# Grouped-query attention taken by pairs of heads, one of each key group, with their scores in the two row halves of the tensor engine's array

## The edit

The grouped-query units come in an order of pairs: head p with head p + 4, which use different key heads. The projected queries are stored with the heads interleaved, so that one transpose of 128 columns brings both heads of a pair, one in partitions 0 to 63 and the other in 64 to 127; the keys of both key heads are transposed once, likewise. The two score matmuls of a pair then read the two halves of the partitions. The order is by pairs too: two scores, two products with the values, two transposes of probabilities on the tensor engine, with a "mod" step at every odd turn; on ScalarE two copies of transposes, then two exponentials. The banks stay as they are.

```diff
@@ -326,7 +327,11 @@
 
         lo, hi = (0, 1, 2, 3), (4, 5, 6, 7)
 
-        def attn_units(l):
+        PAIRED = GH // GKV
+
+        def attn_units(l, kind):
+            if kind == "gqa":
+                return [(p + PAIRED * v, t) for p in range(PAIRED) for t in range(QT[l]) for v in range(GKV)]
             return [(h, t) for h in range(H) for t in range(QT[l])]
 
         def plan_layer(l):
@@ -372,7 +377,7 @@
                 for i, step in attn_order(l, kind):
                     if step == "head":
                         bank.plan((l, kind, "qT", i), (0, 1))
-                        if kind == "mla" or i % 4 == 0:
+                        if kind == "mla" or i == 0:
                             bank.plan((l, kind, "kT", i), (0, 1))
                     elif step == "mod":
                         bank.plan((l, "mod", i), (0, 1))
@@ -405,13 +410,28 @@
 
 
 
-            U = attn_units(l)
+            U = attn_units(l, kind)
             yield 0, "head"
+            if kind == "gqa":
+                mods, n = iter(MODS[l]), len(U)
+                for j in range(n // 2 + 2):
+                    if (j + 1) % QT[l] == 0 and 2 * j + 2 < n:
+                        yield (j + 1) // QT[l], "head"
+                    if j % 2 == 1 and 2 * j < n:
+                        for m in itertools.islice(mods, 1):
+                            yield m, "mod"
+                    if 2 * j < n and not scores_last:
+                        yield from ((2 * j + v, "s") for v in range(2))
+                    if j >= 2 and not scores_last:
+                        yield from ((2 * j - 4 + v, "pv") for v in range(2))
+                    if 1 <= j <= n // 2:
+                        yield from ((2 * j - 2 + v, "pT") for v in range(2))
+                    if 2 * j < n and scores_last:
+                        yield from ((2 * j + v, "s") for v in range(2))
+                return
             for i in range(len(U) + 3):
                 if i + 1 < len(U) and U[i + 1][1] == 0:
                     yield U[i + 1][0], "head"
-                if kind == "gqa" and i % QT[l] == 1 and i // QT[l] < len(MODS[l]):
-                    yield MODS[l][i // QT[l]], "mod"
                 if i < len(U) and not scores_last:
                     yield i, "s"
                 if 2 <= i <= len(U) + 1:
@@ -631,20 +651,24 @@
                     for t in range(T):
                         branch(1, hf, t)
 
-                U = attn_units(l)
                 for kind in ("gqa", "mla"):
+                    U = attn_units(l, kind)
                     pe.wait_ge(s["nrm"], 1 if kind == "gqa" else 3)
                     d = QK if kind == "mla" else GD
-                    kslot = (lambda h: h % 2) if kind == "mla" else (lambda h: h // 4)
                     for i, step in attn_order(l, kind):
                         if step == "head":
                             if kind == "mla":
-                                q_of, k_of = (lambda t, h: q_tm[:, t, h, :]), (lambda t, h: kfull[:, t, h, :])
-                            else:
-                                q_of, k_of = (lambda t, h: gq[:, t, h * GD:(h + 1) * GD]), (lambda t, h: gkv[:, t, (h // 4) * GD:(h // 4 + 1) * GD])
-                            transposes((l, kind, "qT", i), [(q_of(t, i), t * P) for t in range(T)])
-                            if kind == "mla" or i % 4 == 0:
-                                transposes((l, kind, "kT", i), [(k_of(t, i), t * P) for t in range(NT)])
+                                transposes((l, kind, "qT", i), [(q_tm[:, t, i, :], t * P) for t in range(T)])
+                                transposes((l, kind, "kT", i), [(kfull[:, t, i, :], t * P) for t in range(NT)])
+                                continue
+                            key = (l, kind, "qT", i)
+                            bank.wait_free(pe, key)
+                            for t in range(T):
+                                both = gq[:, t, i * GKV * GD:(i + 1) * GKV * GD]
+                                mm = pe.transpose(pb(key)[:, t * P:(t + 1) * P], both, ident)
+                            bank.filled(mm, key)
+                            if i == 0:
+                                transposes((l, kind, "kT", i), [(gkv[:, t, 0:GKV * GD], t * P) for t in range(NT)])
                             continue
                         if step == "mod":
                             modulation(i, l)
@@ -653,10 +677,11 @@
                         k0, k1 = keys_of[t]
                         n = k1 - k0
                         if step == "s":
-                            bank.wait_read(pe, (l, kind, "qT", h))
-                            bank.wait_read(pe, (l, kind, "kT", h if kind == "mla" else h // 4 * 4))
-                            product((l, kind, "s", i), [headT[0:d, h % 2, 0, t * P:(t + 1) * P]],
-                                    [headT[0:d, kslot(h), 1, k0 * P:k1 * P]], n * P)
+                            turn, rows, kslot = (h, slice(0, d), h % 2) if kind == "mla" else (h % PAIRED, slice(h // PAIRED * GD, (h // PAIRED + 1) * GD), 0)
+                            bank.wait_read(pe, (l, kind, "qT", turn))
+                            bank.wait_read(pe, (l, kind, "kT", turn if kind == "mla" else 0))
+                            product((l, kind, "s", i), [headT[rows, turn % 2, 0, t * P:(t + 1) * P]],
+                                    [headT[rows, kslot, 1, k0 * P:k1 * P]], n * P)
                         elif step == "pT":
                             bank.wait_read(pe, (l, kind, "s", i))
                             transposes((l, kind, "pT", i), [(prob[:, i % 2, j * P:(j + 1) * P], j * P) for j in range(n)])
@@ -955,7 +980,8 @@
                 for t in range(NT):
                     copy_of((l, "b4", t), gkv[:, t, :], pb((l, "b4", t))[:, 0:2 * GKV * GD])
                 for t in range(T):
-                    copy_of((l, "b3", t), gq[:, t, :], pb((l, "b3", t))[:])
+                    copy_of((l, "b3", t), gq[:, t, :].rearrange("p (h v d) -> p v h d", v=GKV, d=GD),
+                            pb((l, "b3", t))[:].rearrange("p (v h d) -> p v h d", v=GKV, d=GD))
                 act.wait_ge(s["csq"], 3)
                 act.activation(cstat[:], cstat[:], ACT.Sqrt).then_inc(s["csq"], 1)
                 act.wait_ge(s["st"], 1)
@@ -1000,19 +1026,20 @@
                     ins = act.activation(kfull[:, t, :, NOPE:QK], kpe[:, t, :].unsqueeze(1).to_broadcast([P, H, ROPE]), ACT.Copy)
                 ins.then_inc(s["nrm"], 1)
 
-                U = attn_units(l)
                 for kind in ("gqa", "mla"):
+                    U = attn_units(l, kind)
                     d = QK if kind == "mla" else GD
-                    kslot = (lambda h: h % 2) if kind == "mla" else (lambda h: h // 4)
                     scale = float(d) ** -0.5
                     for i, stage in attn_order(l, kind, scores_last=True):
                         key = (l, kind, stage, i)
                         if stage == "mod":
                             continue
                         if stage == "head":
-                            if kind == "mla" or i % 4 == 0:
-                                key = (l, kind, "kT", i)
-                                copy_of(key, headT[0:d, kslot(i), 1, :], pb(key)[0:d, :])
+                            key = (l, kind, "kT", i)
+                            if kind == "mla":
+                                copy_of(key, headT[0:d, i % 2, 1, :], pb(key)[0:d, :])
+                            elif i == 0:
+                                copy_of(key, headT[:, 0, 1, :], pb(key)[:])
                             continue
                         h, t = U[i]
                         n = keys_of[t][1] - keys_of[t][0]
@@ -1450,7 +1477,8 @@
                         if stage == "head":
                             key = (l, kind, "qT", i)
                             bank.wait_full(dve, key)
-                            bank.read(dve.tensor_copy(headT[0:d, i % 2, 0, 0:T * P], pb(key)[0:d, 0:T * P]), key)
+                            n = d if kind == "mla" else GKV * GD
+                            bank.read(dve.tensor_copy(headT[0:n, i % 2, 0, 0:T * P], pb(key)[0:n, 0:T * P]), key)
                             continue
                         h, t = U[i]
                         n = keys_of[t][1] - keys_of[t][0]
```

More of the change, by code:

```diff
@@ L9 @@
+import itertools
 from contextlib import ExitStack
```

## The program it belongs to

```python
q_g = rms_norm(gq.reshape(b, n, GQA_HEADS, GQA_HD), P['gqa_q_gain'][l])      # 8 heads of 64
k_g = rms_norm(gk.reshape(b, n, GQA_KV_HEADS, GQA_HD), P['gqa_k_gain'][l])   # 2 heads of 64
...
def one_block(qi):
    s = jnp.einsum('bqhgd,bkhd->bhgqk', qi, k, preferred_element_type=jnp.float32) * scale
    p = jax.nn.softmax(s, axis=-1).astype(v.dtype)
    return jnp.einsum('bhgqk,bkhe->bqhge', p, v)
...
qg = q_g.reshape(b, n, GQA_KV_HEADS, GQA_HEADS // GQA_KV_HEADS, GQA_HD)
o_gqa = block_attention(qg, k_g, v_g, GQA_HD ** -0.5).reshape(b, n, GQA_HEADS * GQA_HD) @ P['gqa_w_o'][l]
```

## Where the time went without the edit

| what | value |
|---|---|
| median of 3 runs | 1740.66 us (1736.45 to 1743.26) |
| the profiled execution's own time | 1746.09 us |
| its span | 1744.3 us |
| TensorE (PE) busy | 1531.8 us, 88% |
| VectorE (DVE) busy | 612.8 us, 35% |
| ScalarE (ACT) busy | 344.7 us, 20% |
| mean granted TensorE clock | 0.936 |
| DMA, mean over the span | 208 GB/s |

### One profiled run, no edit

How to read it: one execution, slowest core, us unless ns; L and a number is a source line. 1 busy time by engine, 2 the same in 40 slices (tenths; PEclk the granted TensorE clock), 3 DMA queues, 4 the chain that set the end, 5 groups by cost and what they waited for, 6 DMA issues and landing times.

```text
span 1744.3 us, 17568 instructions
## 1 busy us (share of the span) xinstructions
PE 1531.8 (88%) x6601; PEld 779.9 (45%) x6601; DVE 612.8 (35%) x1556; ACT 344.7 (20%) x716; POOL 108.5 (6%) x186
## 2 busy tenths in 40 slices
PE   2499979999999999478998794999799995999998
PEld 0246434567744444423443231554366444444443
DVE  0308976455511113400011005697443114212112
ACT  1112023246500011111111111124254011111110
POOL 3000000230000000210000011000300000000000
PEclk9799989899999999579999896999899996999999
DMA  9313112695003044459889985234740457599995
GB/s 329 144 48 127 48 49 97 243 355 226 25 20 133 12 176 184 176 185 398 341 317 395 396 322 189 97 128 143 286 151 32 144 215 255 190 380 392 397 392 201
DMA packets 155420, 363.56 MB, mean 208 GB/s; under 512 B 7072, under 2 KB 11552, under 8 KB 155344
## 3 DMA queue, kind: packets, MB, share of 16 engines
q1 hardware_dynamic: 139632, 318.69, 49.5%
q0 software_dynamic: 12400, 32.80, 5.3%
q10 hardware_dynamic: 3312, 11.03, 1.6%
HBM read 345.07 MB, written 17.42 MB: 208 GB/s over the span
## 4 chain that ended last, share of the span: by engine, by line
PE 35%; DMA 8%; DVE 8%; SPq 4%; issue 1%; ACT 0%; POOL 0%; DVEq 0%; POOLq 0%; ACTq 0%
PE bank L735 16%; PE bank L551 12%; DMA slab<-in_moe_w_up 7%; SPq L439 4%; DVE cv L1316 3%; PE bank L545 2%; PE bank L775 1%; PE bank L770 1%; PE bank L532 1%; PE bank L704 0%; DMA y_d<-yg 0%; DVE tmp L1361 0%; DMA yg<-y_d,rowY 0%; PE bank L827 0%; DVE hh L1656 0%
## 5 line engine op out<-in xcount | busy, mean ns | idle before, releaser
L551 PE MATMUL bank<-slab,hT 128*128 128x512 f32 (+2 forms) x1312 | 536.5, 567 | 4.6 <-ACT hT L872 3.1
L551 PEld LDWEIGHTS bank<-slab,hT 128*128 128x128 f32 x1312 | 249.8, 191 | 278.0 <-issue 268.4
L735 PE MATMUL bank<-slab,xgT 128*64 128x512 f32 x1216 | 283.8, 625 | 34.0 <-DMA slab<-in_moe_w_up 22.6
L735 PEld LDWEIGHTS bank<-slab,xgT 128*64 128x64 f32 x1216 | 101.8, 144 | 212.2 <-issue 212.2
L735 PE MATMUL bank<-slab,hhT 128*64 128x512 f32 x608 | 134.7, 595 | 1.4
L1316 DVE SCALAR_TENSOR_TENSOR cv<-ypad,convc,cv 128x512 f32<-128x512 f32 (+1 forms) x240 | 127.2, 609 | 0.0
L551 PE MATMUL bank<-headT 64*128 64x512 f32 (+3 forms) x192 | 92.3, 564 | 11.6 <-DVE headT L1453 8.4
L1478 DVE TENSOR_TENSOR tmp<-bank,sgt 128x512 f32<-128x512 f32 x24 | 16.6, 692 | 220.7 <-ACT sgt L1046 220.7
L532 PE MATMUL bank<-slab,sT 128*2 128x256 f32 x768 | 54.7, 448 | 31.9 <-DMA slab<-in_w_mod 28.1
L735 PEld LDWEIGHTS bank<-slab,hhT 128*64 128x64 f32 x608 | 46.7, 137 | 76.6 <-issue 72.9
L1656 DVE TENSOR_TENSOR hh<-bank,sg 128x512 f32<-128x512 f32 x11 | 7.6, 692 | 186.8 <-PE bank L735 186.8
(11 more groups left out here) (293 smaller groups left out, 1469.2 us busy)
## 6 DMA issues: line engine op xcount, KB each, us to landing
slab<-in_moe_w_gate SPq DMA_DIRECT2D x32, 2048.0 KB, 21.1
slab<-in_moe_w_up SPq DMA_DIRECT2D x32, 2048.0 KB, 19.6
slab<-in_moe_w_down SPq DMA_DIRECT2D x32, 2048.0 KB, 19.2
slab<-in_w_mod SPq DMA_DIRECT2D x24, 2048.0 KB, 9.3
slab<-in_w_in SPq DMA_DIRECT2D x18, 2048.0 KB, 8.4
y_d<-normg POOLq DMA_DIRECT2D x1, 8192.0 KB, 29.3
slab<-in_w_out SPq DMA_DIRECT2D x4, 2048.0 KB, 9.9
y_d<-yg ACTq DMA_DIRECT2D x11, 512.0 KB, 6.3
```

The source lines that it names most:

```text
L551: mm = pe.matmul(pb(key)[0:rows, c:c + n], lhs[k], rhs[k], start=k == 0, stop=k == len(lhs) - 1)
L735: mm = pe.matmul(out[v * CAP:(v + 1) * CAP, :], lhs[:, k, v * CAP:(v + 1) * CAP], cols(slab[slots[v]], k), start=k == 0, stop=k == n - 1)
```

## Forecast, written ahead of the run

The prediction took the tensor engine to bound the first attention. Layer 0 at 1 to 2 us slower and layer 1 at 6 to 7 us faster summed to -5 us from 1740.66: 1735.5 us, within 1726 to 1748.

## On the chip

The edit cost 0.86% of the run time.

The changed kernel took 1753.55 us (median of 6 runs, 1751.98 to 1763.54) against 1738.89 us for the kernel before (6 runs): a ratio of 1.0086 with a 95% interval of 1.0068 to 1.0104. It is slower by some 15 us, where 5 us less was forecast. The profiled execution of the changed kernel is its longest, 1763.54 us with a span of 1760.1 us and a mean granted clock of 0.922 (0.927 to 0.929 in its other five). That of the kernel before is a long one of its kind too (1746.09 us, span 1744.3, clock 0.936), so the spans differ by 15.8 us, about as the medians do.

The account below looks back on a forecast made before the run.

Parts of the forecast that it names:

- What bounds the stage: First attention: the tensor engine limits, about 2.5 us a unit; ScalarE has slack today, but the change adds a wait.
- The overlap of the row halves: Scores of a pair starting together: saves about 1 us a pair for 512 keys, half of that for 256.
- The length of an exposed turn: A pair's turn without a modulation to fill the wait on both score banks: about 6.1 us against 5.0.
- The modulation's wait in layer 1: Layer 1: wider spacing of the modulations removes the 3.6 us wait.
- The halved transposes: Query transposes halved, saving 2.4 us in layer 0, about 1 us in layer 1; key transposes save 0.6 us a layer.
- the added wait: Scores wait for both banks' exponentials; exposed turns and drain cost about 11 us in layer 0, 4.5 us in layer 1.
- the rival: Row halves do not overlap: 11 us of overlap lost, waits stay, 1747 us; no chance of its own given.
- The sum of -5 us: Both layers' attention: layer 0 1 to 2 us slower, layer 1 6 to 7 us faster, together -5 us from 1740.66.

## Afterwards

### Why the prediction was wrong

The main cause of the measured outcome is TensorE's granted clock, which falls to half behind the waits that the new order of steps brings. The new order puts the scores of two heads side by side on the two PSUM banks that scores have, so that each head's next scores wait for the exponential of the last ones. Behind such waits the granted clock was 0.50 for whole windows of 10 us, and the same two products with the values took 3.67 us instead of 2.00. With useless matmuls in these waits, and the waits otherwise kept, the kernel took 1732.25 us instead of 1753.55, 0.38% below the kernel before instead of 0.86% above it. With four banks for the scores, so that there is no wait, it took 1713.39 us, 1.33% below. (These shares are the recorded ratios; a ratio is not the quotient of the medians.)

In shares of the kernel before, at 1740 us: pairing without its wait gains 1.33%, 23 us; the wait at the full clock gives back 1.33 - 0.38 = 0.95%, 17 us; the fall of the clock costs 0.38 + 0.86 = 1.24%, 22 us. Together 15 us slower. The plain differences of the medians are 27, 19 and 21 us. The first of these figures is not of pairing alone: the kernel before has stretches at the lower clock in these stages too (a mean of 0.95 in layer 0 and 0.91 in layer 1), and the one with four banks has fewer (1.00 and 0.94).

Point by point:

- **What bounds the stage.** Said: the tensor engine, with ScalarE's slack used up by the new order. Right: in the changed kernel the tensor engine waited 12.6 us in layer 0 and 4.9 us in layer 1 on exponentials, against 1.4 us and none before.
- **The overlap of the row halves.** Said: the score matmuls of two heads, in the two row halves, run at once and save about 1 us a pair of 512 keys where no wait parts them. Right: the four instructions of a pair took 1.13 us where the two of one head took 1.12.
- **The length of an exposed turn**, a pair's turn with no modulation (the product of the conditioning vector with its weights) to fill the wait. Said: about 6.1 us against 5.0. Right for a tensor engine at its full clock: with the waits filled, such a turn of layer 1 lasted from the end of one pair of transposes, 1248.1 us, to the end of the next, 1254.2 us. In the changed kernel two such turns of layer 1 lasted from 1271.7 to 1279.9 us, 8.2 us, and from 1253.0 to 1262.9 us, 9.9.
- **The modulation's wait in layer 1.** Said: the wider spacing of the modulations removes a wait of 3.6 us ahead of one. Right: no wait ahead of a modulation is left there. With the steps and modulations back in their old places and only the transposes new, it was there, 3.9 us.
- **The halved transposes.** Said: one transpose for two heads saves 5 us, with those of the keys. Not borne out by the time: with the new transposes and the old order of steps the ratio was 1.0004 (0.9989 to 1.0019), though in single traces the two stages were together 5 us shorter.
- **The step that failed.** The sum priced the added wait by its own length, with every matmul around it at the full clock. No term stood for the clock, which cost 22 us, and the rival (row halves that do not overlap, 1747 us) was the wrong one. The sum of -5 us fits the kernel with filled waits, at -0.38% or -7 us, in part by luck. An estimate from the traces: over both stages the kernel before lacks some 11 us of full clock (0.95 over 95.5 us, 0.91 over 72.4), the one with filled waits some 3 us (1.00 over 92.3, 0.95 over 63.6). Those 8 us of gain stood in no term of the sum, and they make up for the 5 us of the transposes that did not show.

The mechanism, though not its price, could have been read from the trace of the kernel before. Once in layer 0 its tensor engine waits on an exponential too, for 1.36 us, and the window around and behind that wait has a granted clock of 0.53. Here is the timeline of that place, and then the window:

```profile
...
323.19 0.74 PE L551 MATMUL bank<-headT 64*128 64x256 f32 x2 [1.36 <-ACT prob L1024]
323.86 1.11 PE L545 MATMUL bank<-cst,prob 128*128 128x128 f32 x4
324.77 1.81 PE L551 MATMUL bank<-gkv,probT 128*128 128x64 f32 x8
326.51 2.07 PE L551 MATMUL bank<-headT 64*128 64x512 f32 x2
...
```

```profile
...
323.00:333.00 10.00, 9.81 (x50) 6.27 (x54) 2.48 (x9) 3.10 (x10) 2.66 (x6) 0.53 0.96 354
...
```

The product with the values is 1.81 us there and 1.00 us elsewhere, the scores 2.07 us and 1.12 us. An estimate from that window: with the clock at 0.53 its 10 us lack 4.7 us of full clock, so one such wait cost that kernel nearly 5 us beside its own 1.36. The change made twelve of them, nine in layer 0 and three in layer 1. At that price they would have cost some 56 us, and the fall of the clock cost 22, so the one case told the sign and here a price far too high. Not each wait was followed by a fall. Behind 1.14 us of idle time ahead of 364.78 us in the changed kernel, the product took 1.10 us, as fast as ever:

```profile
...
364.78 1.55 PE L571 MATMUL bank<-headT 64*128 64x512 f32 x4 [1.14 <-ACT prob L1051]
366.26 1.10 PE L571 MATMUL bank<-gkv,probT 128*128 128x64 f32 x8
...
```

TensorE: Matmul & The Clock Gate, a page of the Trainium skill, advises in its section Why this matters for your kernels against idle gaps in mid-kernel, from a length on that none of these waits on exponentials reached (1.8 us at most). By that rule they would have been harmless and the time about that of the kernel with filled waits, 1732 us; the runs decide otherwise. TensorEngine Tiling (Array Packing), another page of the Trainium skill, warns in its section on the PSUM bottleneck that tiling speeds up TensorE but not the emptying of PSUM. The trace agrees: in the changed kernel the tensor engine waited 17.5 us for ScalarE's exponentials to have read the two banks.

### What to carry to other kernels

When work is paired or batched on one engine, count the buffers between it and the next: a pair in flight needs banks for two pairs, or the deeper batch turns a slack of a whole turn into a wait. Do not price a new wait of the tensor engine by its length alone: look for a place where the same kernel already waits, and read there what the matmuls behind it cost. Do not multiply that price by the number of new waits, as not every wait brings the clock down: here that would have given 56 us for 22. If matmuls longer than usual stand behind short waits, a kernel with useless matmuls in the waits tells in one run what the clock costs; the cure is to remove the wait, here with two more banks, worth 2.2% against the changed kernel.

### What the runs showed of the hardware

In the changed kernel, idle stretches of the tensor engine of 1.1 to 1.8 us, one every 4 to 18 us, were enough for TensorE's granted clock to fall from its upper level (2.4 GHz, 1.00) to its lower one (1.2 GHz, 0.50) for long parts of a stage. In layer 0 the mean was 0.80 over 110 us, and it was 0.50 from 403 to 423 us, where the engine was busy 8.7 and 9.3 us of each 10. With the same stretches filled, so that at most 0.5 us of each was left, the mean was 1.00 over 92 us. Not every stretch had a fall behind it. What decides that was not tried.
